# The gate sums of an output stage as two fp32r passes over a split operand, in place of one fp32 product

## The chip, the cores and the metric

The kernel runs on one core of a Trainium2 chip. The metric is the device time of one execution in microseconds. The core's engines are PE (TensorE, matrix products), DVE (VectorE), ACT (ScalarE), POOL (GpSimd) and SP (SyncE, here only a queue that issues DMAs). Each engine works through its own queue in order; semaphores tie the queues to each other.

## What is computed

One layer of a hybrid model (mLSTM and windowed attention side by side) for 512 latent tokens and 128 context tokens, with D = 2048. The change touches only the gate of the last step:

```
mod = silu(cvec) @ w_ada + b_ada                     # cvec: c for latent tokens, c_ctx for context tokens
shift, scale, gate = split(mod, 3)                   # gate: the last 2048 columns
...
merged = sigmoid(ga) * (y_a @ w_proj_a) + sigmoid(gb) * (y_b @ w_proj_b)
out = rmsnorm(merged @ w_out, norm_post_w)
return x + gate * out
```

`gate` is a row of 2048 numbers for each of the two token groups. In the kernel it is multiplied by `norm_post_w` first, and the product is wanted in all 128 partitions.

## The kernel before

The large products (`w_in`, `w_proj`, `w_out`) have fp32 operands and are made of fp32r products: each operand is split into a high part (a copy with the type fp32r, made by ACT) and a low part (operand minus high part, made by DVE), and PE adds high x high, high x low and low x high in PSUM. Weight halves arrive by SP's DMAs in `RAW` (four slots); `hi(...)` on ACT writes the high part `WH` and counts `hi_done`, `lo(...)` on DVE writes the low part `WL` and counts `lo_done`; PE counts `w_used`, which frees the slot.

The output stage computes `merged @ w_out` in 4 column blocks n of 512 columns, each from 8 weight pieces q. A piece has two row tiles of 128, so per piece there are 5 token blocks x 2 tiles x 3 products = 30 matmuls of 128x512 in PE's `out_products` (L2174). The activations' high and low parts are `XH` and `XL`; their low parts are written by DVE's `low_y` (L1674): `low_y(range(8), ...)`, and later `low_y(range(8, KT), ...)` for the upper eight tiles, which PE needs from q = 4 on.

The gate row is built before that. The array `GS` (128 partitions, two groups, 2048 columns) holds partial sums: partition p holds the part of `silu(cvec) @ w_ada` that comes from the rows of `w_ada` that lie in partition p. DVE adds to it with `gada_step` (L1702) and counts `gada_used`, 36 when all is added. To sum the 128 partitions and have the sum in each of them, PE multiplies `GS` by `ONES`, a 128x128 matrix of ones: `gate_product(j)` for eight pieces j of 512 columns (two groups x four). DVE's `gate_rows(j)` (L1760) takes each result out of PSUM, times `norm_post_w` (in `NPW`, which a DMA of POOL brings; its semaphore is `gs_in`), into `GW`, and counts `gw_done`.

The order is written out by hand. On PE, in block n = 0, the gate products follow the output matmuls of piece q by the table `GATES_AT = [(), (0,), (1,), (2,), (3,), (4, 5), (6, 7), ()]`: product 0 after q = 1, product 1 after q = 2, and so on, two each after q = 5 and q = 6. A product from 2 on waits for `gw_done` of the one two before it, since they share two PSUM banks. On DVE the order is: the low part of the weights of q = 2, `low_y(range(8, KT))`, and then

```
dve.wait_ge(gs_in, 16)
for q in range(2, 9):
    if q > 2:
        lo(0, 0, 2 * T_OUT + q)
    for j in GATES_AT[q - 1]:
        gate_rows(j)
```

On ACT, after the high parts of the activations, `hi` follows for the pieces q = 2 to 8 of this stage, each as soon as PE has freed its slot.

Of the kernel before, what the change touches and what calls it, by code (L numbers as in the profile page):

```python
# [7 lines left out]
F32 = mybir.dt.float32  # L8
# [5 lines left out]
P = 128  # L14
# [190 lines left out]
def hybrid_layer(nc, x_prompt, x_sample, cache_k, cache_v, state_C, state_n, state_m, c, c_ctx, w_ada, b_ada,  # L205
# [10 lines left out]
    with ExitStack() as ctx:  # L216
        def sb(name, shape, dt=F32):
            return ctx.enter_context(nc.sbuf_tensor(name, shape, dt))

        def sem(name):  # L220
            return ctx.enter_context(nc.semaphore(name))
# [17 lines left out]
        MODS = sb("MODS", [P, 32, 2])  # L239
        SCL = sb("SCL", [P, KT, 2])  # L240
        CS = sb("CS", [P, KT, 4], F32R)
        ONES = sb("ONES", [P, P])
        SS = sb("SS", [P, 5])
        RSTD = sb("RSTD", [P, 5])
        COLS = sb("COLS", [P, 5, 100])
# [16 lines left out]
        def work(n, shape=None, **kw):  # L262
# [94 lines left out]
        XRB = [XR[:, b, :] if b < 3 else RAW[:, 2 * (b - 3):2 * (b - 3) + 2, :].rearrange("p s n -> p (s n)")  # L357
               for b in range(5)]
        GS = WORK[:, xr_at:xr_at + 2 * D].rearrange("p (v n) -> p v n", v=2)
        NPW = WORK[:, xr_at + 2 * D:xr_at + 3 * D]  # L360
        AR = NPW.rearrange("p (s n) -> p s n", s=2)
        SSQ = work(20, "p (b n) -> p b n", b=5)
# [3 lines left out]


        rows_in, const_in, x_in, aconst_in = sem("rows_in"), sem("const_in"), [sem(f"x_in{b}") for b in range(5)], sem("aconst_in")
        m0_in, mnull = sem("m0_in"), sem("mnull")
        raw_in = [sem(f"raw_in{i}") for i in range(4)]  # L370
        gada_in = [sem(f"gada_in{i}") for i in range(2)]
        start_in = [sem(f"start_in{i}") for i in range(START_RAW)]
# [4 lines left out]
            sem(n) for n in ("silu_e", "silu_done", "rows_t", "vc_done", "cs_done"))  # L377
        ada_row, ada_t, ada_out = sem("ada_row"), sem("ada_t"), sem("ada_out")
        gada_used, gacc_init, gada_k = sem("gada_used"), sem("gacc_init"), sem("gada_k")
        gacc_zero, gs_in, ones_set = sem("gacc_zero"), sem("gs_in"), sem("ones_set")  # L380


        t_raw, t_hi, t_lo, s_ready = sem("t_raw"), sem("t_hi"), sem("t_lo"), sem("s_ready")
# [9 lines left out]
            sem(n) for n in ("scan_in", "scan_t", "scan_e", "scan_ln", "scan_rows", "scan_stored"))  # L393
        cols_psum, cols_done = sem("cols_psum"), sem("cols_done")

        pads_zero, att_in, att_vz, prep_psum, roped, kv_out, kvo_ready, ez_done = (
            sem(n) for n in ("pads_zero", "att_in", "att_vz", "prep_psum", "roped", "kv_out", "kvo_ready", "ez_done"))
        s_psum, neg_max, probs, probs_t, probs_t_sb, o_psum, o_ready, ot_psum, yb_done = (
            sem(n) for n in ("s_psum", "neg_max", "probs", "probs_t", "probs_t_sb", "o_psum", "o_ready", "ot_psum",
                             "yb_done"))  # L400

        ones_col, ml_in, ml_kv, ml_sv, ml_gates_in, ml_vt, ml_vt_sb, ml_s, ml_pre, ml_decay, ml_p, ml_sp, ml_pp, ml_w, ml_qs, ml_kw = (
            sem(n) for n in ("ones_col", "ml_in", "ml_kv", "ml_sv", "ml_gates_in", "ml_vt", "ml_vt_sb", "ml_s", "ml_pre", "ml_decay", "ml_p",
                             "ml_sp", "ml_pp", "ml_w", "ml_qs", "ml_kw"))
        ml_uf, ml_ufd, ml_ub, ml_ubd, ml_up, ml_upd, ml_cb, ml_cbd, ml_state_out = (
            sem(n) for n in ("ml_uf", "ml_ufd", "ml_ub", "ml_ubd", "ml_up", "ml_upd", "ml_cb", "ml_cbd", "ml_state_out"))
# [261 lines left out]
        def _(pool):  # L668
            chain = Chain(pool, pool_chain)

            nc.gpsimd.memset(HP[:, :], -0.5).then_inc(mnull, 1)

            for n, (s, used) in enumerate(((yb_done, 1), (kv_out, 16), (ml_ya, 1), (ml_state_out, 16),
                                           (merged, 1), (o_sq, 1), (gada_used, 4))):
# [6 lines left out]
                pool.wait_ge(out_ready, i + (t + 1))  # L681
                pool.dma_start(proj[bass.ds(row * P, P), :], OUTS[:, t % 2, :]).then_inc(spilled[t % 2], 16)

            nc.gpsimd.memset(ONES[:, :], 1.0).then_inc(ones_set, 1)

            chain.link(nc.gpsimd.memset(BIAS[0:36, :], 0.0))
            chain.link(nc.gpsimd.memset(M0R[0:36, :], 0.0))
# [4 lines left out]
            for r in range(2):  # L692
                pool.dma_start(M0R[32 * r:32 * r + 4, :],
                               state_m[0, 0, r].rearrange("(p o) -> p o", o=1)).then_inc(scan_in, 16)
            pool.wait_ge(mnull, 1)
            for b in range(5):
                pool.wait_ge(ms_done, b + 1)
                nc.gpsimd.tensor_tensor(RSTD[:, b:b + 1], SS[:, b:b + 1], HP[:, 0:1], ALU.pow).then_inc(rstd_done, 1)
# [40 lines left out]
            pool.wait_ge(cols_done, 1)  # L739
            pool.dma_start(AC, constants[:, C_PERM:C_END]).then_inc(aconst_in, 16)  # L740
            chain.link(nc.gpsimd.memset(KK[:, 0:P], 0.0))
            nc.gpsimd.memset(KK[:, P + LAT:2 * P + LAT], 0.0).then_inc(pads_zero, 1)
            for t in range(L1_TILES):
                if t == L1_TILES - 1:
                    pool.wait_ge(yb_done, 10 * KV_HEADS + 1)
                    pool.wait_ge(kv_out, 32 * KV_HEADS + 16)
                    nc.gpsimd.memset(VT[:, :, MD:MD + 1], 1.0).then_inc(ones_col, 1)
                spill(T_L1 + t, 0, RB_GA + t)

            def head_rows(rb, h):  # L750
# [25 lines left out]
            merge_gates(0, 0)  # L776
            merge_gates(1, 1)
            pool.wait_ge(ml_state_out, 128 * M_HEADS + 16)
            nc.gpsimd.memset(GS, 0.0).then_inc(gacc_zero, 1)
            pool.wait_ge(gacc_zero, 1)  # L780
            for v in range(2):
                pool.dma_start(GS[0:1, v, :], b_ada[0:1, 4096:6144]).then_inc(gacc_init, 16)
            with pool.Fori(1, 8) as i:
# [19 lines left out]
        def _(act):  # L803
# [288 lines left out]
            def out_square(n, b):  # L1092
# [30 lines left out]
        def _(dve):  # L1123
# [632 lines left out]
            def gate_rows(j):  # L1756
# [2 lines left out]
                cs = slice(512 * (j % 4), 512 * (j % 4) + 512)  # L1759
                V.tensor_tensor(GW[:, j // 4, cs], bank[5 + j % 2][:, :], NPW[:, cs], ALU.mult).then_inc(gw_done, 1)  # L1760

            dve.wait_ge(gs_in, 16)
            for q in range(2, 9):
                if q > 2:
                    lo(0, 0, 2 * T_OUT + q)
                for j in GATES_AT[q - 1]:
                    gate_rows(j)
            dve.wait_ge(gw_done, 8)
# [17 lines left out]
        def _(pe):  # L1786
# [184 lines left out]
            def prepare(kv):  # L1971

                pe.wait_ge(aconst_in, 16)
                pe.wait_ge(out_ready, T_L1)
                pe.wait_ge(pads_zero, 1)
                pe.wait_ge(att_in, 9 * 16 * kv + 9 * 16)
                pe.wait_ge(yb_done, 10 * kv + 1)
                for j, x in enumerate((KK[:, P:P + LAT], QT[:, 0, 0:LAT], QT[:, 1, 0:LAT])):
                    pe.matmul(ab[j][:, :], perm, x, start=True, stop=True)
                for b in range(5):  # L1980
                    transpose(ab[3][:, HD * b:HD * b + HD], VVT[0:HD, b * P:(b + 1) * P], HD)
                transpose(ab[3][:, 320:384], KK[0:HD, 768:896], HD)
                transpose(ab[3][:, 384:512], CKG).then_inc(prep_psum, 1)
# [80 lines left out]
            with pe.Fori(0, M_HEADS) as h:  # L2064
# [35 lines left out]
                for r in range(4 * L2_TILES):  # L2100
                    s, part = divmod(r, 2)
                    if r == 2:
                        token_major()
                    if r == 4:
                        pe.wait_ge(ml_vt_sb, h + 1)
                        pe.wait_ge(ml_in, 48 * h + 48)
                        for i in range(NB):
                            ins = key_query(ab[i], slice(i * P, (i + 1) * P), slice(0, LAT), LAT)
                        ins.then_inc(ml_s, 1)
                    if r == 7:  # L2110
                        pe.wait_ge(ones_col, 1)
                        pe.wait_ge(ml_sv, 96 * h + 96)
                        pe.wait_ge(ml_qs, h + 1)
                        pe.wait_ge(ml_pp, h + 1)
                        read_out(0).then_inc(ml_uf, 1)
                    if r == 9:
                        pe.wait_ge(ml_ufd, h + 1)
                        read_out(1).then_inc(ml_ub, 1)
                    if r == 10:
                        pe.wait_ge(ml_ubd, h + 1)  # L2120
                        for d in range(2):
                            pe.matmul(ab[d][:, 0:257], PP[:, d, :], VT[:, NB, :], start=True, stop=True)
                        state(0).then_inc(ml_up, 1)
# [64 lines left out]
            def gate_product(q):  # L2188
                if q >= 2:
                    pe.wait_ge(gw_done, q - 1)  # L2190

                pe.matmul(bank[5 + q % 2][:, :], ONES[:, :], GS[:, q // 4, 512 * (q % 4):512 * (q % 4) + 512],
                          start=True, stop=True).then_inc(gw_psum, 1)

            for n in range(4):
                for q in range(8 if n < 3 else 4):
# [5 lines left out]
                    ins.then_inc(w_used, 1)  # L2202
                    if n == 0:
                        if q == 1:
                            pe.wait_ge(ones_set, 1)
                            pe.wait_ge(gada_used, 36)
                        for j in GATES_AT[q]:
                            gate_product(j)
            for b in range(5):
# [41 lines left out]
```

## Time and profile before

| | us |
|---|---|
| median of 3 runs (lowest, highest) | 2060.58 (2058.68, 2060.62) |
| the profiled execution, its own time | 2061.41 |
| its span | 2059.8 |
| PE busy | 2015.0 (98%) |
| DVE busy | 1210.0 (59%) |
| ACT busy | 704.6 (34%) |
| POOL busy | 110.1 (5%) |

The span is that of the profiled execution from its first to its last instruction; its own time has 1.6 us around that. Busy time of PE counts matmul records, whose ends overlap the start of the next. A record's duration (390 to 400 ns for a 128x512 matmul) is therefore longer than the distance to the next one's start.

### The profile page before, as it was taken

Reading aid. Unit: us, or ns where it says so; the run is one execution under the profiler, and the core shown is the slowest. Engines: PE = TensorE matmul, PEld = TensorE weight load, DVE = VectorE, ACT = ScalarE, POOL = GpSimd, SP = SyncE. Lnnn points to the kernel's source line nnn. Section 1 sums busy time; section 2 is a strip of 40 time slices with the busy share of each in tenths; the row PEclk is TensorE's granted clock in tenths of the full one; section 3 lists DMA queues with packets and bytes.
Section 4 is the critical chain, followed back from the end, with each engine's and each line's share of the span. In section 5 each row is a group of like instructions: output and inputs, shape, how many; then the busy total and the mean of one; then the engine's idle time right before and its main releaser. Section 6 shows DMA issues by size and latency. Waiting matters only on the chain.

```text
span 2059.8 us, 33132 instructions
## 1 busy us (share of the span) xinstructions
PE 2015.0 (98%) x12802; PEld 1862.7 (90%) x12802; DVE 1210.0 (59%) x2077; ACT 704.6 (34%) x1048; POOL 110.1 (5%) x193
## 2 busy tenths in 40 slices
PE   6999999999999999999999999999999999999998
PEld 3579999999999999999899899989899999987886
DVE  5878866666666666644545543535454777772224
ACT  6764333333333333334434343223231422232221
POOL 1001000000000000000000000000000200000000
PEclk9999999999999999999999999999999999999999
DMA  9962343433333333352332314446253666643224
GB/s 342 345 196 86 102 118 108 122 108 113 107 107 107 111 115 115 106 164 61 87 92 56 103 55 132 93 128 171 73 140 81 212 210 188 188 155 124 80 77 158
DMA packets 295000, 269.40 MB, mean 131 GB/s; under 512 B 17904, under 2 KB 243944, under 8 KB 292880
## 3 DMA queue, kind: packets, MB, share of 16 engines
q1 hardware_dynamic: 282272, 214.74, 35.8%
q0 software_dynamic: 12656, 53.68, 7.3%
q8 instruction: 48, 0.79, 0.2%
q14 instruction: 24, 0.20, 0.0%
HBM read 230.55 MB, written 37.82 MB: 130 GB/s over the span
## 4 chain that ended last, share of the span: by engine, by line
PE 91%; DVE 4%; DMA 2%; issue 1%; ACT 1%; POOL 0%; SPq 0%; DVEq 0%; POOLq 0%; ACTq 0%
PE bank L1877 22%; PE bank L1957 11%; PE bank L1886 11%; PE bank L1950 10%; PE bank L1951 10%; PE bank L2174 10%; PE bank L1788 3%; PE bank L2025 2%; PE bank L1851 2%; PE bank L2088 2%; PE bank L1832 2%; PE bank L2079 1%; PE bank L2090 1%; PE bank L1995 1%; DMA Y<-in_x_sample_dram 1%
## 5 line engine op out<-in xcount | busy, mean ns | idle before, releaser
L1877 PE MATMUL bank<-XH,WH 128*128 128x320 f32 x1664 | 391.4, 316 | 1.5 <-issue 0.9
L1877 PE MATMUL bank<-XL,WH 128*128 128x320 f32 x1664 | 378.9, 309 | 0.0
L815 ACT ACTIVATE WH<-RAW 128x1024 fp32r<-128x1024 f32 x134 | 141.8, 1058 | 651.6 <-PE bank L1886 509.3
L931 ACT ACTIVATE WH<-RAW 128x1024 fp32r<-128x1024 f32 x176 | 186.5, 1060 | 347.2 <-PE bank L1957 275.2
L1332 DVE TENSOR_TENSOR WL<-RAW,WH 128x1024 fp32r<-128x1024 f32 x176 | 215.1, 1222 | 127.3 <-ACT WH L931 127.3
L1877 PEld LDWEIGHTS bank<-XH,WH 128*128 128x128 f32 x1664 | 276.1, 188 | 6.5 <-issue 4.1
L1877 PEld LDWEIGHTS bank<-XL,WH 128*128 128x128 f32 x1664 | 278.3, 188 | 0.0
L1886 PE MATMUL bank<-XH,WL 128*128 128x320 f32 x1664 | 266.2, 310 | 0.0
L1886 PEld LDWEIGHTS bank<-XH,WL 128*128 128x128 f32 x1664 | 248.2, 188 | 0.0
L1131 DVE TENSOR_TENSOR WL<-RAW,WH 128x1024 fp32r<-128x1024 f32 x132 | 160.8, 1220 | 140.5 <-ACT WH L815 136.2
L1951 PE MATMUL bank<-XL,WH 128*128 128x320 f32 x648 | 191.2, 309 | 0.0
L1950 PE MATMUL bank<-XH,WH 128*128 128x320 f32 x648 | 191.2, 309 | 0.0
L1376 DVE TENSOR_TENSOR OUTS<-bank,OUTS 128x320 f32<-128x320 f32 x189 | 90.3, 490 | 81.2 <-PE bank L1957 79.0
L1950 PE MATMUL bank<-TW,WH 128*128 128x320 f32 x432 | 127.6, 309 | 0.0
L1951 PE MATMUL bank<-TW,WH 128*128 128x320 f32 x432 | 127.5, 308 | 0.0
L1951 PE MATMUL bank<-TY,WH 128*128 128x320 f32 x432 | 127.4, 309 | 0.0
L1950 PE MATMUL bank<-TY,WH 128*128 128x320 f32 x432 | 127.4, 309 | 0.0
L1950 PEld LDWEIGHTS bank<-XH,WH 128*128 128x128 f32 x648 | 121.7, 188 | 0.0
L1951 PEld LDWEIGHTS bank<-XL,WH 128*128 128x128 f32 x648 | 121.6, 188 | 0.0
L2174 PE MATMUL bank<-WH,XH 128*128 128x512 f32 x300 | 119.5, 398 | 0.2 <-DVE WL L1131 0.2
L2174 PE MATMUL bank<-WH,XL 128*128 128x512 f32 x300 | 116.9, 390 | 0.0
L2174 PE MATMUL bank<-WL,XH 128*128 128x512 f32 x300 | 116.8, 389 | 0.0
(256 smaller groups left out, 3115.5 us busy)
## 6 DMA issues: line engine op xcount, KB each, us to landing
RAW<-in_w_in_dram SPq DMA_DIRECT2D x167, 512.0 KB, 3.8
WORK<-in_w_ada_dram SPq DMA_DIRECT2D x71, 512.0 KB, 5.0
proj_dram<-OUTS POOLq DMA_DIRECT2D x92, 320.0 KB, 2.5
RAW<-in_w_out_dram SPq DMA_DIRECT2D x32, 512.0 KB, 3.9
RAW<-in_w_ada_dram SPq DMA_DIRECT2D x25, 512.0 KB, 5.7
WORK<-proj_dram SPq DMA_DIRECT2D x20, 640.0 KB, 7.1
WORK<-proj_dram POOLq DMA_DIRECT2D x32, 320.0 KB, 3.3
RAW<-in_w_proj_a_dram SPq DMA_DIRECT2D x16, 512.0 KB, 4.9
```

Source lines behind the costliest of these rows:

```text
L815: nc.scalar.activation(WH[:, w_slot(gs), :], RAW[:, slot, :], ACT.Copy).then_inc(hi_done, 1)
L931: ins = nc.scalar.activation(WH[:, (j + p) % 2, :], pair_raw(j, p), ACT.Copy)
L1131: V.tensor_tensor(WL[:, w_slot(gs), :], RAW[:, gs % 4, :], WH[:, w_slot(gs), :].bitcast(F32), ALU.subtract).then_inc(lo_done, 1)
L1332: V.tensor_tensor(WL[:, w, :], pair_raw(j, p), WH[:, w, :].bitcast(F32), ALU.subtract)\
L1376: V.tensor_tensor(cols(*out), pair_bank(j, p)[:, 0:HALF_TOK], cols(*x), ALU.add).then_inc(done, n)
L1788: return pe.transpose(out, in_, ident[0:k, 0:k])
L1877: pe.matmul(banks[n][:, 0:HALF_TOK], wh[:, k, :], x[:, k0 + k, n * HALF_TOK:(n + 1) * HALF_TOK], start=(first and k == 0 and wi == 0), sto ...
L1886: ins = pe.matmul(banks[n][:, 0:HALF_TOK], wl[:, k, :], XH[:, k0 + k, n * HALF_TOK:(n + 1) * HALF_TOK], start=False, stop=(last and k == 7))
L1950: pe.matmul(out, wh[:, k, :], bh[:, k, :], start=(k == 0), stop=False)
L1951: pe.matmul(out, wh[:, k, :], bl[:, k, :], start=False, stop=False)
L1957: ins = pe.matmul(out, wl[:, k, :], bh[:, k, :], start=False, stop=(k == 7))
L2174: ins = pe.matmul(bank[(5 * n + b) % 8][:, :], x[:, kt, b * P:(b + 1) * P], w[:, k, :], start=(first and k == 0 and wi == 0), stop=(last a ...
```

## The change

`GS` is split as the operands of the large products are. ACT's new `gate_high(j)` copies a piece of `GS` into `GH` with the type fp32r and counts `gate_hi`. `GH` lies where `GW` lies; a piece of `GW` is written only after PE has used the piece of `GH`. DVE's new `gate_low(j)` writes `GL` = `GS` - `GH` over `GS` and counts `gate_lo`. `ONES` becomes fp32r. PE's `gate_product(j)` multiplies `ONES` by `GH` and by `GL` and adds the two in PSUM; it waits for `gate_lo` of its piece where the first one waited for `gada_used` before. Besides, five semaphores that each told of one memset on POOL (`mnull`, `ones_set`, `pads_zero`, `ones_col`, `gacc_zero`) become one, `filled`, which counts 1 to 5 in POOL's order.

```
-        ONES = sb("ONES", [P, P])
+        ONES = sb("ONES", [P, P], F32R)
...
+        GH = TW[:, 0:2 * D].rearrange("p (g n) -> p g n", g=2)
+        GL = TW[:, xr_at:xr_at + 2 * D].rearrange("p (v n) -> p v n", v=2)
...
-            nc.gpsimd.memset(ONES[:, :], 1.0).then_inc(ones_set, 1)
+            nc.gpsimd.memset(ONES[:, :].bitcast(F32), 1.0).then_inc(filled, 1)
...
+            def gate_high(j):
+
+                cs = slice(512 * (j % 4), 512 * (j % 4) + 512)
+                act.wait_ge(gada_used, 36)
+                nc.scalar.activation(GH[:, j // 4, cs], GS[:, j // 4, cs], ACT.Copy).then_inc(gate_hi, 1)
+
             for q in range(1, 8):
                 hi(0, 0, 2 * T_OUT + 1 + q)
+                for j in GATES_AT[q]:
+                    gate_high(j)
...
+            def gate_low(j):
+
+                dve.wait_ge(gate_hi, j + 1)
+                cs = slice(512 * (j % 4), 512 * (j % 4) + 512)
+                V.tensor_tensor(GL[:, j // 4, cs], GS[:, j // 4, cs], GH[:, j // 4, cs].bitcast(F32),
+                                ALU.subtract).then_inc(gate_lo, 1)
+
             dve.wait_ge(gs_in, 16)
             for q in range(2, 9):
                 if q > 2:
                     lo(0, 0, 2 * T_OUT + q)
+                for j in GATES_AT[q - 1]:
+                    gate_low(j)
                 for j in GATES_AT[q - 1]:
                     gate_rows(j)
...
-                pe.matmul(bank[5 + q % 2][:, :], ONES[:, :], GS[:, q // 4, 512 * (q % 4):512 * (q % 4) + 512],
-                          start=True, stop=True).then_inc(gw_psum, 1)
+                pe.wait_ge(gate_lo, q + 1)
+                for m, x in enumerate((GH, GL)):
+                    ins = pe.matmul(bank[5 + q % 2][:, :], ONES[:, :], x[:, q // 4, 512 * (q % 4):512 * (q % 4) + 512],
+                                    start=(m == 0), stop=(m == 1))
+                ins.then_inc(gw_psum, 1)
...
                         if q == 1:
-                            pe.wait_ge(ones_set, 1)
-                            pe.wait_ge(gada_used, 36)
+                            pe.wait_ge(filled, 2)
                         for j in GATES_AT[q]:
                             gate_product(j)
```

On PE, between the output matmuls of q = 1 and those of q = 2, there stood before:

```order
L2174 MATMUL bank<-WL,XH 128x512
L2174 MATMUL bank<-WH,XL 128x512
L2192 MATMUL bank<-WORK,ONES 128x512 [waits gada_used,ones_set]
L2174 MATMUL bank<-WH,XH 128x512 [waits m_lo,lo_done]
L2174 MATMUL bank<-WL,XH 128x512
```

and now:

```order
L2196 MATMUL bank<-WL,XH 128x512
L2196 MATMUL bank<-WH,XL 128x512
L2216 MATMUL bank<-TW,ONES 128x512 [waits gate_lo,filled]
L2216 MATMUL bank<-TW,ONES 128x512
L2196 MATMUL bank<-WH,XH 128x512 [waits m_lo,lo_done]
```

One product became two, and the first of them waits for DVE's `gate_lo`. `TW` is the fp32r name of the memory `WORK`.

On DVE, from the last `gada_step` through the first two gate products, there stood before:

```order
L1702 SCALAR_TENSOR_TENSOR WORK<-WORK,VC 128x512
L1131 TENSOR_TENSOR WL<-RAW,WH 128x1024 [waits hi_done]
L1674 TENSOR_TENSOR XL<-Y,XH 128x640 [waits m_hi] x8
L1760 TENSOR_TENSOR WORK<-bank,WORK 128x512 [waits gw_psum,gs_in,m_lo]
L1131 TENSOR_TENSOR WL<-RAW,WH 128x1024 [waits hi_done]
L1760 TENSOR_TENSOR WORK<-bank,WORK 128x512 [waits gw_psum]
```

and now:

```order
L1715 SCALAR_TENSOR_TENSOR WORK<-WORK,VC 128x512
L1144 TENSOR_TENSOR WL<-RAW,WH 128x1024 [waits hi_done]
L1687 TENSOR_TENSOR XL<-Y,XH 128x640 [waits m_hi] x8
L1779 TENSOR_TENSOR TW<-WORK,TW 128x512 [waits gate_hi,gs_in,m_lo]
L1773 TENSOR_TENSOR WORK<-bank,WORK 128x512 [waits gw_psum]
L1144 TENSOR_TENSOR WL<-RAW,WH 128x1024 [waits hi_done]
L1779 TENSOR_TENSOR TW<-WORK,TW 128x512 [waits gate_hi]
L1773 TENSOR_TENSOR WORK<-bank,WORK 128x512 [waits gw_psum]
```

`gate_low` (L1779) stands behind the eight `low_y` subtractions, ahead of each `gate_rows` (L1773).

## Rows read from the trace of the kernel before

**Rows 1.** The page's head: span, and busy time by engine.

```profile
span 2059.8 us, 33132 instructions
PE 2015.0 (98%) x12802; PEld 1862.7 (90%) x12802; DVE 1210.0 (59%) x2077; ACT 704.6 (34%) x1048; POOL 110.1 (5%) x193
```

**Rows 2.** The chain that ended last, output stage: start us, us, what.

```profile
1825.34 13.63 PE bank L2174 x60
1838.97 0.86 PE bank L2192 x2
1839.83 6.84 PE bank L2174 x30
...
1893.87 54.72 PE bank L2174 x240
```

**Rows 3.** Stretch: length, busy time by engine, granted clock, DMA share, GB/s.

```profile
1940.00:2030.00 90.00, 89.93 (x395) 73.80 (x394) 24.37 (x25) 22.81 (x36) 1.05 (x2) 1.00 0.24 73
```

**Rows 4.** Line 2192, all its matmuls: duration ns min/median/max, first and last start.

```profile
L2192 PE MATMUL bank<-WORK,ONES x16: 590/591/592, 1838.8 to 1879.5; 128*128 128x512 f32 x16
```

**Rows 5.** DVE in order of time: start us, us, [idle before].

```profile
1836.65 1.22 DVE L1131 TENSOR_TENSOR WL<-RAW,WH 128x1024 fp32r<-128x1024 f32 x1
1837.79 5.97 DVE L1674 TENSOR_TENSOR XL<-Y,XH 128x640 fp32r<-128x640 f32 x8
1843.79 0.69 DVE L1760 TENSOR_TENSOR WORK<-bank,WORK 128x512 f32<-128x512 f32 x1
1844.40 1.22 DVE L1131 TENSOR_TENSOR WL<-RAW,WH 128x1024 fp32r<-128x1024 f32 x1
1847.57 0.69 DVE L1760 TENSOR_TENSOR WORK<-bank,WORK 128x512 f32<-128x512 f32 x1 [1.96 <-PE bank L2192]
```

**Rows 6.** ACT in order of time.

```profile
1835.13 1.05 ACT L815 ACTIVATE WH<-RAW 128x1024 fp32r<-128x1024 f32 x1
1839.07 1.06 ACT L815 ACTIVATE WH<-RAW 128x1024 fp32r<-128x1024 f32 x1 [2.89 <-PE bank L2174]
```

**Rows 7.** POOL's issue of the norm weights, and its size and us to landing.

```profile
1837.03 0.54 POOL L790 DMA_DIRECT2D WORK<-in_norm_post_w_dram  x1 [35.29 <-DVE WORK L1702]
...
WORK<-in_norm_post_w_dram POOLq DMA_DIRECT2D x1, 1024.0 KB, 4.9
```

**Rows 8.** PE's restart behind a DVE instruction, in order of time.

```profile
1892.59 1.23 DVE L1131 TENSOR_TENSOR WL<-RAW,WH 128x1024 fp32r<-128x1024 f32 x1 [2.49 <-ACT WH L815]
...
1893.87 0.50 PE L2174 MATMUL bank<-WH,XH 128*128 128x512 f32 x1 [0.16 <-DVE WL L1131]
...
1894.20 0.40 PE L2174 MATMUL bank<-WL,XH 128*128 128x512 f32 x1
```

**Rows 9.** PE in order of time, near the start of the kernel.

```profile
18.31 0.59 PE L1832 MATMUL bank<-WH,CS 128*4 128x512 f32 x1 [3.89 <-DVE WL L1149]
18.69 0.63 PE L1832 MATMUL bank<-WL,CS 128*4 128x512 f32 x1
19.12 0.63 PE L1832 MATMUL bank<-WH,CS 128*4 128x512 f32 x1
...
30.53 0.59 PE L1832 MATMUL bank<-XH,CS 128*4 128x512 f32 x1 [2.35 <-DVE XL L1149]
```

**Rows 10.** Stretches of 1 us, columns as in rows 3 (clock third from the end).

```profile
16.00:17.00 1.00, 0.00 (x0) 0.00 (x0) 0.15 (x1) 0.99 (x2) 0.56 (x1) 0.78 0.95 393
23.00:24.00 1.00, 1.00 (x5) 0.36 (x4) 0.41 (x1) 1.00 (x3) 0.00 (x0) 0.81 1.02 434
30.00:31.00 1.00, 0.47 (x2) 0.17 (x3) 1.00 (x2) 1.00 (x2) 1.00 (x1) 0.60 1.06 412
33.00:34.00 1.00, 1.00 (x9) 1.00 (x8) 0.03 (x1) 0.60 (x1) 0.00 (x0) 0.69 1.06 412
2051.00:2052.00 1.00, 0.25 (x2) 0.00 (x0) 0.00 (x0) 0.69 (x2) 0.00 (x0) 1.00 0.93 393
2054.00:2055.00 1.00, 0.00 (x0) 0.00 (x0) 1.00 (x2) 0.00 (x0) 0.00 (x0) 0.65 0.00 0
```

More of the change, by code:

```diff
@@ L368, in hybrid_layer @@
         rows_in, const_in, x_in, aconst_in = sem("rows_in"), sem("const_in"), [sem(f"x_in{b}") for b in range(5)], sem("aconst_in")
-        m0_in, mnull = sem("m0_in"), sem("mnull")
+        m0_in, filled = sem("m0_in"), sem("filled")
         raw_in = [sem(f"raw_in{i}") for i in range(4)]
@@ L379, in hybrid_layer @@
         gada_used, gacc_init, gada_k = sem("gada_used"), sem("gacc_init"), sem("gada_k")
-        gacc_zero, gs_in, ones_set = sem("gacc_zero"), sem("gs_in"), sem("ones_set")
+        gs_in = sem("gs_in")
+        gate_hi, gate_lo = sem("gate_hi"), sem("gate_lo")
         t_raw, t_hi, t_lo, s_ready = sem("t_raw"), sem("t_hi"), sem("t_lo"), sem("s_ready")
@@ L394, in hybrid_layer @@
         cols_psum, cols_done = sem("cols_psum"), sem("cols_done")
-        pads_zero, att_in, att_vz, prep_psum, roped, kv_out, kvo_ready, ez_done = (
-            sem(n) for n in ("pads_zero", "att_in", "att_vz", "prep_psum", "roped", "kv_out", "kvo_ready", "ez_done"))
+        att_in, att_vz, prep_psum, roped, kv_out, kvo_ready, ez_done = (
+            sem(n) for n in ("att_in", "att_vz", "prep_psum", "roped", "kv_out", "kvo_ready", "ez_done"))
         s_psum, neg_max, probs, probs_t, probs_t_sb, o_psum, o_ready, ot_psum, yb_done = (
@@ L400, in hybrid_layer @@
                              "yb_done"))
-        ones_col, ml_in, ml_kv, ml_sv, ml_gates_in, ml_vt, ml_vt_sb, ml_s, ml_pre, ml_decay, ml_p, ml_sp, ml_pp, ml_w, ml_qs, ml_kw = (
-            sem(n) for n in ("ones_col", "ml_in", "ml_kv", "ml_sv", "ml_gates_in", "ml_vt", "ml_vt_sb", "ml_s", "ml_pre", "ml_decay", "ml_p",
+        ml_in, ml_kv, ml_sv, ml_gates_in, ml_vt, ml_vt_sb, ml_s, ml_pre, ml_decay, ml_p, ml_sp, ml_pp, ml_w, ml_qs, ml_kw = (
+            sem(n) for n in ("ml_in", "ml_kv", "ml_sv", "ml_gates_in", "ml_vt", "ml_vt_sb", "ml_s", "ml_pre", "ml_decay", "ml_p",
                              "ml_sp", "ml_pp", "ml_w", "ml_qs", "ml_kw"))
@@ L669, in _ @@
             chain = Chain(pool, pool_chain)
-            nc.gpsimd.memset(HP[:, :], -0.5).then_inc(mnull, 1)
+            nc.gpsimd.memset(HP[:, :], -0.5).then_inc(filled, 1)
             for n, (s, used) in enumerate(((yb_done, 1), (kv_out, 16), (ml_ya, 1), (ml_state_out, 16),
@@ L694, in _ @@
                                state_m[0, 0, r].rearrange("(p o) -> p o", o=1)).then_inc(scan_in, 16)
-            pool.wait_ge(mnull, 1)
+            pool.wait_ge(filled, 1)
             for b in range(5):
@@ L741, in _ @@
             chain.link(nc.gpsimd.memset(KK[:, 0:P], 0.0))
-            nc.gpsimd.memset(KK[:, P + LAT:2 * P + LAT], 0.0).then_inc(pads_zero, 1)
+            nc.gpsimd.memset(KK[:, P + LAT:2 * P + LAT], 0.0).then_inc(filled, 1)
             for t in range(L1_TILES):
@@ L746, in _ @@
                     pool.wait_ge(kv_out, 32 * KV_HEADS + 16)
-                    nc.gpsimd.memset(VT[:, :, MD:MD + 1], 1.0).then_inc(ones_col, 1)
+                    nc.gpsimd.memset(VT[:, :, MD:MD + 1], 1.0).then_inc(filled, 1)
                 spill(T_L1 + t, 0, RB_GA + t)
@@ L778, in _ @@
             pool.wait_ge(ml_state_out, 128 * M_HEADS + 16)
-            nc.gpsimd.memset(GS, 0.0).then_inc(gacc_zero, 1)
-            pool.wait_ge(gacc_zero, 1)
+            nc.gpsimd.memset(GS, 0.0).then_inc(filled, 1)
+            pool.wait_ge(filled, 5)
             for v in range(2):
@@ L1974, in prepare @@
                 pe.wait_ge(out_ready, T_L1)
-                pe.wait_ge(pads_zero, 1)
+                pe.wait_ge(filled, 3)
                 pe.wait_ge(att_in, 9 * 16 * kv + 9 * 16)
@@ L2110, in _ @@
                     if r == 7:
-                        pe.wait_ge(ones_col, 1)
+                        pe.wait_ge(filled, 4)
                         pe.wait_ge(ml_sv, 96 * h + 96)
```

## The prediction

> **What bounds the kernel now.** I read the page's head first, then the chain of waits in the output stage, then each engine's rows in order of time around the first gate product. The head shows PE busy 98% of a span of 2059.8 us [rows 1]. The chain through the output stage is PE alone: 60 matmuls in 13.63 us, a gate product of 0.86 us, 30 matmuls in 6.84 us, and so on, up to a block of 240 in 54.72 us, which is 0.228 us each [rows 2]. Later, in 1940 to 2030 us, PE is busy 89.93 of 90 us [rows 3]. So every microsecond that PE loses at a gate product is in the end time, and every one saved there comes off it. There is no later wait of PE in which a delay could vanish.
>
> **What it removes.** A gate product is one fp32 product in the program and two matmul records of 591 ns on the chip, 16 for 8 products [rows 4]. What counts is not that latency but what the chain gives to it: 0.86 us, the distance from the end of one run of 30 to the start of the next [rows 2]. Now it is two fp32r passes of the same shape (128x128 weights, 512 columns) as the output matmuls, at 0.228 us each, 0.456 us. Saved: 0.404 us each, 8 times, **3.23 us**. Bounds: 0 if the pair keeps its 0.86 us, 3.23 if it behaves like its neighbours. I take 3.23, since both passes have the form of the 240 matmuls.
>
> On this term a page of the Trainium skill gives another figure. "TensorE: Matmul & The Clock Gate", section "Back-to-back issue gap", puts a warm matmul of N columns at N/2.4 + 2.5 ns, 216 ns for 512. By it two passes take 0.432 us and the saving is an estimated 3.4 us, not 3.2; the row of 0.228 us decides here.
>
> **What it adds on ACT and DVE.** Eight ACT copies of 128x512 (`gate_high`) and eight DVE subtractions of the same size (`gate_low`). The wider 128x1024 copy takes 1.06 us on ACT [rows 6], so each takes less than that. ACT idles 2.89 us ahead of 1839.07 [rows 6] and DVE 1.96 us ahead of 1847.57 [rows 5], so the work itself is hidden, from the second product on. The subtraction I price at 0.69 us, the record of the 128x512 DVE product at 1843.79. Bounds: 0.61 (half of the 1.22 us at 1024 columns) and 0.75 (an eighth of the 5.97 us that eight at 640 columns take) [rows 5].
>
> **The first gate product.** This is where the sum is decided. PE now waits for `gate_low(0)`. Today PE starts product 0 at 1838.97 by the chain [rows 2], and it needs nothing of DVE's recent work: DVE is in the middle of `low_y(range(8, KT))`, 5.97 us from 1837.79, and takes up `gate_rows(0)` only at 1843.79 [rows 5]. The result of the product lies unused for about 4 us. After the change `gate_low(0)` stands in DVE's queue exactly where `gate_rows(0)` stands now, behind all eight subtractions of `low_y`, and PE's queue is in order, so all of the q = 2 matmuls stand behind the wait. Are its other inputs there by then? `gate_high(0)` stands behind an ACT copy that ends at 1836.19 [rows 6] and waits for the last `gada_step`, done when DVE goes on at 1836.65 [rows 5]; with at most 1.06 us it ends by 1837.8. The norm weights (`gs_in`) are issued at 1837.03 and land after 4.9 us, at 1841.9 [rows 7]. So low_y is last.
>
> `gate_low(0)` runs 1843.79 to 1844.48. PE starts 0.05 us behind the end of a DVE instruction that it waits for (1892.59 + 1.23 = 1893.82, PE at 1893.87), and its first matmul after such a wait is followed by the next after 0.33 us and not 0.228 [rows 8]. So PE goes on at 1844.53, which is 5.56 us after 1838.97, and loses 0.10 more: 5.66 us, **5.7 us**.
>
> What is late next: `gate_rows(0)` comes after the product, at about 1845.3, and the weight subtraction behind it, now at 1844.40 [rows 5], starts at about 1846.0 and ends by 1847.3. PE wants that weight (of q = 3) only after the run of 30 and product 1, at 1844.5 + 0.6 + 6.84 + 0.46 = 1852.4. The cover is 5 us, so it costs nothing. `gate_low(1)` follows it and ends by 1848, 3.9 us ahead of product 1. From there each round gives DVE 0.69 + 1.22 + 0.69 us (2.6; 4.0 in the two rounds with two products) in a period of 7.3 us or more. A cover gone would cost its excess in each of the rounds. The renamed semaphores (`filled` with counts 1 to 5) count memsets of one engine in its own order; they cost nothing.
>
> **The clock.** A PE that has been busy without a break now stands still for 5.6 us. What this trace shows of that: PE is quiet for 3.89 us ahead of 18.31, from 14.42, and for 2.35 us ahead of 30.53, from 28.18 [rows 9]. In the first case the granted clock falls in 16 to 17 us (mean 0.78, between 1.00 and 0.50, so at 16.56) and rises in 23 to 24 (0.81, at 23.38), 6.8 us later; in the second it falls at 30.20 and rises at 33.62, after 3.4 us; at the end PE stops at 2051.25 and the clock falls at 2054.30, 3.05 us on [rows 10]. In the low stretch matmuls of 512 columns start every 0.43 us (18.69 to 19.12) [rows 9], in place of 0.228: the 1.2 GHz level, at which 0.47 of the time is lost. The stop here is 5.6 us long, longer than either of the quiet times that PE came back from, so I expect the fall. Falling 2.0 to 3.05 us into the stop, the low clock starts at 1841.0 to 1842.0. The long low stretch of 6.8 us is the one in which PE came back 1.75 us after the fall, the short one that in which it came back after 0.33 us. Here it comes back after 2.5 to 3.5 us, so the long one is nearest: low until 1847.8 to 1848.8, 3.3 to 4.3 us of which PE works. Cost 0.47 times that, 1.5 to 2.0; a later fall would move it up. With the short stretch it is 0 to 0.4. Bounds: 0 and 0.47 x 6.8 = 3.2. I take **1.7 us**.
>
> The Trainium skill has a rule that speaks against this change in the same sense: "TensorE: Matmul & The Clock Gate", section "What's actually happening", says that the throttled state is the default and that activity releases it. Its section "Terms" prices a throttled stretch at its time x (1 - K/N), here half: an estimate of 1.7 to 2.2 us for 3.3 to 4.3 us. By it the sum would be 0.2 us above mine.
>
> **The sum.** 5.7 - 3.2 + 1.7 = **+4.2 us**. The profiled execution took 2061.41 us around its span of 2059.8, 0.83 above the median of the three runs, 2060.58. On its own time the sum gives 2065.6, on the median **2064.8**, 0.20% above. That is just where a measurement of this kernel begins to tell a change from none (0.2%, 4.1 us).
>
> **The rivals.**
> 1. *The stop costs no clock*, because the clock holds, or is back before PE is. For it: PE was dense before, and the only such stop in the trace lets it hold 3.05 us. Against: the stop is 2.5 us longer than that. +5.7 - 3.2 = +2.5, 2063.1 us: no change that can be told. Chance 10%.
> 2. *The gain wins*: faster. The mechanism is the order on DVE: if `gate_low(0)` comes less than 3.2 us after PE wants it, the eight cheaper products win. It would have to end by about 1842.1 and so start by 1841.4, 2.4 us before `low_y` ends. If PE met no wait at all it is -3.2, 2057.4 us. Against: DVE's rows run without a gap from 1836.65 to 1843.79 and nothing in the change shortens them. 3%.
> 3. *The pair of passes doesn't cost less than the one product*, from a price of changing operands or kinds that today hides in the 0.86. Then only wait and clock are left, +7.4, 2068.0 us. Against: neighbours of the same form at 0.228. 3%.
> 4. *Other products wait too*, since DVE or ACT is late in later rounds: from the point at which 3.9 us of cover are used up. One microsecond in each of seven rounds gives +11, 2072 us. 2%.
> 5. *What is forecast*, the stop with its clock: 82%, of itself 2063.4 to 2066.6 by the bounds of the clock term and the spread of the three runs, with a little over half above 2064.7.
>
> **How the numbers follow.** Slower by over 0.2%: 0.45 of case 5's 0.82, and cases 3 and 4, 0.50. Within 0.2%: 0.37 of case 5, and case 1, 0.47. Faster: 0.03. The range takes in case 1 from below (2063.1, less a microsecond for the spread of the runs) and the upper clock bound (+5.7, 2066.3, and as much again above): 2062.2 to 2067.2.
>
> **What the changed profile would show.** One stop of PE ahead of the first gate product, 5.5 to 5.8 us, put down to DVE's subtraction, and no other ahead of a gate product. The stretches between runs of 30 at 0.46 us in place of 0.86. The granted clock at 0.5 for some microseconds from about 1842, and the first matmuls after the stop 0.43 us apart. PE busy throughout from then on. The prediction is wrong if the stop is shorter, the clock stays at 1.00, or the pair keeps 0.86.

## The result, and the profile after

The changed kernel takes 2066.05 us (median of 15 runs, 2062.91 to 2068.02), the kernel before 2060.89 us (15 runs, 2058.68 to 2062.74). The ratio is 1.0022, with a 95% interval from 1.0015 to 1.0030: slower by 0.22%, 4.5 us by the ratio. The forecast was +4.2 us and 2064.8 us, in a range of 2062.2 to 2067.2.

The chain that ended last in the changed kernel, in the output stage (start us, us, what), as in [rows 2]:

```profile
1843.58 0.70 DVE TW L1779
1844.28 0.14 issue
1844.42 1.19 PE bank L2216 x2
1845.61 8.66 PE bank L2196 x30
1854.27 0.46 PE bank L2216 x2
1854.72 6.82 PE bank L2196 x30
...
1876.09 0.93 PE bank L2216 x4
...
1898.53 54.71 PE bank L2196 x240
```

A gate product (L2216) now takes 0.46 us between two runs of 30, not 0.86 [rows 2]; two take 0.93. The first one is the exception: it and the run behind it take 1.19 + 8.66 us, where 0.46 + 6.84 would do, and ahead of it the chain leaves PE and goes to DVE's `gate_low` (L1779). The 0.14 us of issue is the time from the end of `gate_low(0)` to PE's restart.

PE in order of time around the stop (a bracket is the engine's idle time and what ended it):

```profile
1838.36 0.39 PE L2196 MATMUL bank<-WH,XL 128*128 128x512 f32 x1
1844.42 1.19 PE L2216 MATMUL bank<-TW,ONES 128*128 128x512 f32 x2 [5.67 <-DVE TW L1779]
1845.41 0.63 PE L2196 MATMUL bank<-WH,XH 128*128 128x512 f32 x1
...
1848.82 0.63 PE L2196 MATMUL bank<-WH,XL 128*128 128x512 f32 x1
1849.25 0.47 PE L2196 MATMUL bank<-WH,XH 128*128 128x512 f32 x1
1849.56 0.40 PE L2196 MATMUL bank<-WL,XH 128*128 128x512 f32 x1
1849.79 0.39 PE L2196 MATMUL bank<-WH,XL 128*128 128x512 f32 x1
```

PE stands still for 5.67 us. Behind it records are 0.63 us long and 0.43 us apart until 1849.25, then 0.39 long and 0.23 apart.

DVE in order of time, against [rows 5]:

```profile
1837.57 5.97 DVE L1687 TENSOR_TENSOR XL<-Y,XH 128x640 fp32r<-128x640 f32 x8
1843.58 0.69 DVE L1779 TENSOR_TENSOR TW<-WORK,TW 128x512 fp32r<-128x512 f32 x1
1845.65 0.69 DVE L1773 TENSOR_TENSOR WORK<-bank,WORK 128x512 f32<-128x512 f32 x1 [1.38 <-PE bank L2216]
1846.25 1.22 DVE L1144 TENSOR_TENSOR WL<-RAW,WH 128x1024 fp32r<-128x1024 f32 x1
1847.39 0.69 DVE L1779 TENSOR_TENSOR TW<-WORK,TW 128x512 fp32r<-128x512 f32 x1
```

The eight subtractions of `low_y` take the same 5.97 us; `gate_low(0)` follows them directly, and PE goes on when it is done. Its other two inputs were there long before:

```profile
1836.56 0.63 ACT L1112 ACTIVATE TW<-WORK 128x512 fp32r<-128x512 f32 x1 [0.60 <-DVE WORK L1715]
...
1836.82 0.54 POOL L795 DMA_DIRECT2D WORK<-in_norm_post_w_dram  x1 [35.30 <-DVE WORK L1715]
```

ACT's `gate_high(0)` (L1112) is done at 1837.19. The DMA of the norm weights is issued at 1836.82 and lands 4.8 us later, at 1841.6, 1.9 us before `low_y` ends. In the second round `gate_low(1)` ends at 1848.08, 6.2 us ahead of its product.

The granted clock (third number from the end), in stretches of 1 us:

```profile
1841.00:1842.00 1.00, 0.00 (x0) 0.00 (x0) 1.00 (x3) 0.00 (x0) 0.00 (x0) 1.00 0.98 381
1842.00:1843.00 1.00, 0.00 (x0) 0.00 (x0) 1.00 (x3) 0.00 (x0) 0.00 (x0) 0.80 0.34 131
1843.00:1844.00 1.00, 0.00 (x0) 0.00 (x0) 0.96 (x2) 0.00 (x0) 0.00 (x0) 0.50 0.00 0
...
1849.00:1850.00 1.00, 1.00 (x5) 0.80 (x4) 0.00 (x0) 0.00 (x0) 0.00 (x0) 0.79 0.91 252
1850.00:1851.00 1.00, 1.00 (x6) 0.82 (x5) 0.00 (x0) 0.00 (x0) 0.00 (x0) 1.00 0.50 191
```

It falls to the 1.2 GHz level at 1842.60 (mean 0.80 over that microsecond), 3.85 us into the stop, and is back at 2.4 GHz at 1849.42. PE works 5.0 us at the low level.

To compare runs I use the **length of the stage**: from the first output matmul to the matmul at which PE begins the second weight piece of block n = 1, which in every profiled execution is marked by a wait for DVE's weight subtraction. In the kernel before it is 1893.87 [rows 8] minus 1825.18, 68.69 us. In the changed one it is 1898.53 minus 1824.96, 73.57 us, +4.88.

```profile
1824.96 0.39 PE L2196 MATMUL bank<-WH,XH 128*128 128x512 f32 x1
...
1898.53 0.50 PE L2196 MATMUL bank<-WH,XH 128*128 128x512 f32 x1 [0.16 <-DVE WL L1144]
```

The spans differ by 2064.5 - 2059.8 = 4.7 us, so the whole difference lies in this stage, and none in what precedes it, such as the renamed semaphores.

### The profile page after: what moved, and what is told of

Read it like the earlier page. It is cut to its first block, busy times and chain, and to the rows that moved or that the text cites. A ratio compares the mean times of both kernels' runs of the same rounds, so it can differ in the third digit from the quotient of the medians.

```text
span 2064.5 us, 33154 instructions
## 1 busy us (share of the span) xinstructions
PE 2014.0 (98%) x12802; PEld 1864.2 (90%) x12802; DVE 1215.1 (59%) x2085; ACT 708.6 (34%) x1056; POOL 109.7 (5%) x193
## 4 chain that ended last, share of the span: by engine, by line
PE 90%; DVE 5%; DMA 2%; issue 1%; ACT 1%; SPq 0%; POOL 0%; DVEq 0%; POOLq 0%; ACTq 0%
PE bank L1899 22%; PE bank L1908 11%; PE bank L1979 11%; PE bank L1972 10%; PE bank L1973 10%; PE bank L2196 9%; PE bank L1810 3%; PE bank L2047 2%; PE bank L1873 2%; PE bank L2110 2%; PE bank L1854 2%; PE bank L2101 1%; PE bank L2112 1%; PE bank L2017 1%; DMA Y<-in_x_sample_dram 1%
```

## The experiments

Stage lengths come from one profiled execution each, ratios from timed runs against the kernel before on the same chip.

| run | stage us | against before | stop of PE us | ratio, 95% interval |
|---|---|---|---|---|
| before | 68.69 | | 0 | |
| changed | 73.57 | +4.88 | 5.67 | 1.0022, 1.0015 to 1.0030 |
| changed, second execution (e6) | 73.00 | +4.31 | 5.7 | |
| changed, third execution (e10) | 73.68 | +4.99 | 5.7 | |
| e1_products_later | 65.32 | -3.37 | 0 | 0.9984, 0.9975 to 0.9993 |
| e2_wait_alone | 76.04 | +7.35 | 4.94 | 1.0039, 1.0026 to 1.0053 |
| e3_stop_filled | 71.23 | +2.54 | 0.60 | 1.0014, 1.0005 to 1.0023 |
| e4_low_first | 66.24 | -2.45 | 0.60 | 0.9993, 0.9984 to 1.0002 |
| e5_two_low_first | 65.78 | -2.91 | 0.17 | 0.9994, 0.9985 to 1.0003 |
| e7_high_pass_alone | 63.45 | -5.24 | 0 | 0.9978, 0.9969 to 0.9988 |
| e8_stop_half_filled | 72.77 | +4.08 | 3.07 | 1.0023, 1.0012 to 1.0034 |
| e9_fp32_later | 68.62 | -0.07 | 0 | 1.0003, 0.9994 to 1.0012 |

### The gate products in another place (e1_products_later)

```
-GATES_AT = [(), (0,), (1,), (2,), (3,), (4, 5), (6, 7), ()]
+GATES_AT = [(), (), (), (0, 1), (2, 3), (4, 5), (6, 7), ()]
```

> The changed kernel with its gate products two pieces later: products 0 and 1 after q = 3, then two each after q = 4, 5 and 6. Theory A (the loss is the place of product 0 ahead of DVE's low_y, with the stop and its low clock behind it): DVE has written gate_low(0) and (1) before PE asks, no stop, clock 1.00 throughout, and only the saving of 8 x 0.40 us is left: -3.2 us against the kernel before, about 0.9984 of it, and each pair of products takes 0.93 us between the runs of 30. Theory B (the split operand costs PE something of its own wherever it stands, as changed operands or kinds of product): it stays slower than before, by 1 to 5 us, with stretches of PE that are slow with no stop ahead of them.

Theory A held. The chain of this run:

```profile
1825.49 27.23 PE bank L2196 x120
1852.71 0.93 PE bank L2216 x4
1853.64 6.82 PE bank L2196 x30
```

PE runs through 120 matmuls with no gate product and no stop; a pair of products takes 0.93 us, and the granted clock is 1.00 throughout the stretch. The ratio of 0.9984 is what 3.2 us come to. So nothing in the split operand is slow by itself (theory B falls); it was the place of product 0. This kernel beats both the kernel before and the changed one.

### The control for it (e9_fp32_later)

The same table in the kernel before, with its fp32 products.

> The kernel before, with its fp32 products, in the places of e1_products_later (two each after q = 3, 4, 5 and 6). It is the control for that run. Theory A: the kernel before has no stop there, so moving its products changes nothing: the stage keeps its 68.7 us, each pair of products 1.72 us, and the time is that of the kernel before within 0.1%. Then all of the gain of e1_products_later is the cheaper pair. Rival F: part of that gain comes from the new places (fewer gaps in the order, one round less on DVE), and this one is faster than the kernel before by 1 us or more as well.

```profile
1828.43 27.23 PE bank L2174 x120
1855.65 1.72 PE bank L2192 x4
```

The stage keeps its length within 0.07 us and the time is the same. The place brings nothing in itself; all of e1's gain is the pair of passes at 0.93 us in place of 1.72. Rival F falls.

### The wait alone, with nothing split (e2_wait_alone)

In the kernel before:

```
                 if q >= 2:
                     pe.wait_ge(gw_done, q - 1)
+                if q == 0:
+                    pe.wait_ge(m_lo, KT)
```

> The kernel before, with its fp32 gate products, and one wait more: product 0 waits for the last low_y subtraction on DVE (m_lo at 16). Nothing is split. Theory A: PE stops from 1838.8 to about 1843.8, 4.9 us, by the DVE rows of before; the clock falls 2 to 3.9 us into it and costs 1.5 to 2.5 us of the matmuls behind it; nothing is saved: +6.5 to +7.5 us against the kernel before (1.0032 to 1.0036). Theory B (the low clock and the slow matmuls come from the fp32r products on the split operand, not from the stop): only the stop, +4.9 us, and the clock stays at 1.00.

```profile
1839.64 0.39 PE L2174 MATMUL bank<-WH,XL 128*128 128x512 f32 x1
1844.96 2.04 PE L2194 MATMUL bank<-WORK,ONES 128*128 128x512 f32 x2 [4.94 <-DVE XL L1674]
1846.02 1.42 PE L2174 MATMUL bank<-WH,XH 128*128 128x512 f32 x1
1847.23 0.63 PE L2174 MATMUL bank<-WL,XH 128*128 128x512 f32 x1
```

The granted clock at its fall:

```profile
1842.00:1843.00 1.00, 0.00 (x0) 0.00 (x0) 1.00 (x2) 0.00 (x0) 0.00 (x0) 0.89 0.89 356
```

The stop is 4.94 us, the clock falls, and the first product and the run behind it take 2.04 + 8.08 us in this run's chain in place of 0.86 + 6.84: 2.42 us lost. 4.94 + 2.42 = 7.36, and the stage is 7.35 us longer. The fp32 products, untouched, see the same slow matmuls behind the stop. So both terms of the loss belong to the wait, neither to the split.

### The stop filled with work (e3_stop_filled, e8_stop_half_filled)

e3, on PE; e8 has `range(11)` in place of `range(22)`:

```
                 if q >= 2:
                     pe.wait_ge(gw_done, q - 1)
 
+                if q == 0:
+                    for _ in range(22):
+                        pe.matmul(bank[7][:, :], ONES[:, :], XH[:, 0, 0:512], start=True, stop=True)
                 pe.wait_ge(gate_lo, q + 1)
```

> The changed kernel with 22 matmuls of ONES by a tile of XH into the unused bank 7 ahead of product 0, 5.0 us of work that PE does in the time in which it would stand still; their result is used by nothing. Theory A (part of the loss, 2.4 us, is the clock, which falls since PE stands still): the wait behind them is about 0.6 us, product 0 begins where it does in the changed kernel, the clock stays at 1.00, and the kernel is 2.4 us faster than the changed one, +2.4 us against the kernel before (1.0012). Theory C (the clock falls for a reason that has nothing to do with the stop, or the matmuls behind the stop are slow for another reason): as slow as the changed kernel, +4.9 us.

> As e3_stop_filled with 11 matmuls in place of 22: 2.5 us of the time are filled and PE stands still for about 3.2 us. It tells whether a stop of this length costs clock. In the changed kernel the clock fell 3.85 us into the stop, at the end of the kernel before it fell 3.05 us after PE's end. Theory A1 (a stop of 3.2 us is short enough): clock 1.00 and +2.5 us against the kernel before, as with 22. Theory A2 (it isn't): the clock falls shortly before PE goes on, or behind it, and stays at 0.50 for 3.4 or 6.8 us: 1.6 to 3.2 us more, +4 to +5.7 us against the kernel before. I lean to A2, 6 to 4, since 2.35 us of quiet were enough near the start of the kernel before.

With 22 matmuls, the chain, and the granted clock from 1840 to 1848:

```profile
1844.63 0.74 PE bank L2219 x2
1845.37 6.85 PE bank L2196 x30
```

```profile
1840.00:1848.00 8.00, 7.40 (x33) 5.76 (x32) 6.96 (x10) 0.72 (x2) 0.00 (x0) 1.00 0.34 137
```

PE still cannot pass `gate_low(0)` and goes on at the same point of DVE's work, but the clock stays at 1.00 and the run behind it takes 6.85 us, not 8.66. The stage is 2.34 us shorter than the changed kernel's, +2.54 us against before, where 2.4 was expected. Theory C falls. What is left of the loss is in the main the stop less the saving, 5.7 - 3.2 = 2.5.

This run also prices the restart of PE by itself, since the clock is whole: the first product and the run take 0.74 + 6.85 us, 0.29 more than 0.46 + 6.84. The same price shows behind the short waits of e4 (0.25) and e5 (0.27) further down, so a restart costs about 0.27 us beside the stop.

With 11 matmuls the stop is 3.07 us:

```profile
1845.91 0.73 PE L2219 MATMUL bank<-TW,ONES 128*128 128x512 f32 x2 [3.07 <-DVE TW L1779]
```

The granted clock in the run with 11:

```profile
1845.00:1846.00 1.00, 0.09 (x1) 0.09 (x1) 0.82 (x2) 0.00 (x0) 0.00 (x0) 1.00 0.00 0
1846.00:1847.00 1.00, 1.00 (x4) 0.82 (x5) 0.33 (x1) 0.00 (x0) 0.00 (x0) 0.75 0.00 0
...
1849.00:1850.00 1.00, 1.00 (x4) 0.81 (x3) 0.10 (x1) 0.00 (x0) 0.00 (x0) 0.54 0.44 33
```

A2 held in this profiled execution. The clock is still 1.00 when PE goes on at 1845.91; it falls at 1846.50, 3.66 us after PE had stopped and 0.6 us after it had gone on, and stays low until 1849.92, 3.4 us. All of that is working time of PE, so a stop of little more than half the length still costs 1.86 us beside itself (0.73 + 8.43 in its chain, against 0.46 + 6.84), 0.27 of it for the restart and 1.59 for the clock. That other executions of e8 see the fall too is likely and not shown: the timed ratios, 1.0023 for e8 and 1.0014 for e3, have intervals that overlap.

### The subtraction ahead of low_y (e4_low_first, e5_two_low_first)

On DVE:

```
             lo(0, 0, 2 * T_OUT + 2)
+            gate_low(0)
             low_y(range(8, KT), m_hi, m_lo)
             dve.wait_ge(m_lo, KT)
...
                 for j in GATES_AT[q - 1]:
-                    gate_low(j)
+                    if j > 0:
+                        gate_low(j)
```

The definition of `gate_low` moves up with it. e5 has `gate_low(1)` behind the `dve.wait_ge(m_lo, KT)` as well, and `if j > 1`.

> The changed kernel with gate_low(0) taken ahead of low_y(range(8, KT)) on DVE; gate_low(1) to (7) stay where they are. Theory A: gate_low(0) runs at 1837.8 to 1838.5 and product 0 meets no stop. Product 1 is then wanted at 1838.9 + 0.46 + 6.84 = 1846.2, but gate_low(1) comes behind low_y (to 1844.4), gate_rows(0) and the weight subtraction, and ends at about 1847.7: a stop of about 1.5 us ahead of product 1, in which the clock may hold, as it does in the three quiet times of 0.99 to 1.19 us near the start of the kernel before. -3.2 + 1.5 = -1.7 us against the kernel before (0.9992). Rival D (product 0 waits for ACT's copy or for the norm weights and not for low_y): the stop ahead of product 0 stays, at 3 us or more, and the kernel stays slower than before.

> As e4_low_first, and gate_low(1) right behind low_y, ahead of gate_rows(0). Theory A: gate_low(1) ends at about 1845.1, a microsecond before product 1 is wanted (1846.2), no product waits, the clock stays at 1.00: -3.2 us against the kernel before (0.9984), the same as with the products two pieces later. Rival E (moving the subtractions forward delays something else on DVE, the upper low parts of the activations or the weights' low part, by as much as it saves): PE stops at q = 3 or q = 4 for 0.5 us or more, and the gain is smaller than 2.7 us.

The stop ahead of product 0 is gone in both, so ACT's copy did not hold it. These two runs do not clear the norm weights, since `gate_low(0)` now stands ahead of DVE's wait for them (`gs_in`) as well; what clears them is the changed kernel's own trace, where they land 1.9 us before `low_y` ends, and `gate_low(0)` begins 0.04 us after that end. So rival D falls. In e4 the first stop stands ahead of product 1:

```profile
1848.35 0.73 PE L2218 MATMUL bank<-TW,ONES 128*128 128x512 f32 x2 [0.60 <-DVE TW L1746]
```

It is 0.60 us, not 1.5, and the clock stays at 1.00. `gate_low(1)` ended 21.65 us into the stage, where the expectation counted on 22.5: the three DVE instructions behind `low_y` add 2.46 us, not the 3.3 allowed for them. Their durations in [rows 5] add up to 2.6 us (0.69 + 1.22 + 0.69), and each starts a little before the one ahead has ended; the other 0.7 us of the expectation has no source. In e5 no gate product waits. Instead PE waits at q = 3 for the weights' low part:

```profile
1846.23 0.50 PE L2199 MATMUL bank<-WH,XH 128*128 128x512 f32 x1 [0.17 <-DVE WL L1144]
```

The run behind it takes 7.09 us in the chain and not 6.82. That is rival E, at 0.4 us of the 3.4 that e1 gained: less than the 0.5 named for that rival, but it is why e5's stage is 0.46 us longer than e1's. Its timed ratio, 0.9994, is nearer to no change than the stage says (0.9986), and its interval takes in both; the single times of one kernel spread over 2 to 5 us, and the timed runs can't rank e1, e4 and e5. The stages can.

### One pass alone (e7_high_pass_alone)

```
-                for m, x in enumerate((GH, GL)):
+                for m, x in enumerate((GH,)):
...
-                                    start=(m == 0), stop=(m == 1))
+                                    start=True, stop=True)
```

> The kernel of e1_products_later with the pass over the low part left out of each gate product (GH alone is multiplied, so the gate sums lack the low part of the operand). It prices one pass where PE never waits. Theory A: 0.23 us a pass, so the stretches between the runs of 30 fall from 0.93 to 0.46 us for two products, and the kernel is 8 x 0.228 = 1.8 us faster than e1_products_later, -5.0 us against the kernel before (0.9976). Rival: a product has a fixed price beside its passes, from the change of operands: then a product of one pass costs more than half of one of two, 0.3 us or more.

```profile
1853.64 0.46 PE bank L2216 x2
1854.10 6.82 PE bank L2196 x30
```

Two products of one pass take 0.46 us, against 0.93 with two passes. A pass costs 0.23 us and a product nothing beside its passes. The stage is 1.87 us shorter than e1's, 8 x 0.234.

### The changed kernel again (e6_changed_again, e10_changed_third)

> The changed kernel once more, one look. The stop of PE ahead of product 0 is one of DVE's order and is 5.5 to 5.8 us again. Where in it the clock falls is not fixed by the program: theory A has it fall 2 to 4 us into the stop, and the loss behind it between 1.5 and 3 us, so that the span moves by up to 1.5 us between looks with nothing else changed.

> The changed kernel, a third look. Stop 5.7 us again. In the first two looks the clock fell 3.85 and 3.3 us into the stop, and rose 5.0 and 4.1 us after PE had gone on, for 2.45 and 1.9 us of loss. Theory A: loss again 0.47 times the time at the low clock after the restart, between 1.5 and 3 us.

The expectation of e10 has the second execution wrong: there the clock fell 2.65 us into the stop, not 3.3, and rose 3.8 us after PE had gone on, not 4.1. The table sets the executions side by side, with e2 and e8. Loss is what the first product and the run behind it take beyond 0.46 + 6.84 (for e2 beyond 0.86 + 6.84). The last two columns compare the loss without the restart's 0.27 us with 0.47 of the time that PE works at the low clock.

| run | stop | clock falls after PE's stop by | clock low for | of it PE works | loss | less 0.27 | 0.47 x PE's low time |
|---|---|---|---|---|---|---|---|
| changed | 5.67 | 3.85 | 6.8 | 5.0 | 2.55 | 2.28 | 2.35 |
| second execution | 5.7 | 2.65 | 6.8 | 3.8 | 1.99 | 1.72 | 1.79 |
| third execution | 5.7 | 4.06 | 6.8 | 5.2 | 2.65 | 2.38 | 2.44 |
| e2_wait_alone | 4.94 | 2.75 | 6.8 | 4.6 | 2.42 | 2.15 | 2.16 |
| e8_stop_half_filled | 3.07 | 3.66 | 3.4 | 3.4 | 1.86 | 1.59 | 1.60 |

The last two columns agree within 0.07 us in all five. So a restart and the low clock account for the loss to within that.

The stop is the same in all three executions of the changed kernel, and the moment of the fall is not. The fall and the chain of the third:

```profile
1844.00:1845.00 1.00, 0.00 (x0) 0.00 (x0) 1.00 (x2) 0.00 (x0) 0.00 (x0) 0.64 0.00 0
...
1845.89 1.19 PE bank L2216 x2
1847.08 8.76 PE bank L2196 x30
```

and of the second:

```profile
1842.00:1843.00 1.00, 0.00 (x0) 0.00 (x0) 1.00 (x2) 0.00 (x0) 0.00 (x0) 0.83 0.89 356
...
1845.68 1.19 PE bank L2216 x2
1846.87 8.10 PE bank L2196 x30
```

## Why the prediction held, and where it was off

**The saving.** Predicted 3.23 us, 0.404 per product. The chains give 0.86 before and 0.46 after, e9 and e1 give 1.72 and 0.93 for a pair, and the stages of e9 and e1 differ by 3.30. Right. The Trainium skill, "FP8 and Floating Point Precision", section "TensorE Precision Notes", says that true fp32 takes four passes through the array. By that rule the change goes from four passes to two; the trace is near it, as 0.86 us is 3.8 of the fp32r passes of 0.228 us. The other rule that the prediction weighed, 216 ns for a matmul of 512 columns from the Trainium skill, "TensorE: Matmul & The Clock Gate", section "Back-to-back issue gap", would have two passes at 0.432; e7 measures 0.23 for one, the row of before and not the page's number.

**The stop.** Predicted at 5.56 us, measured 5.67. The 0.1 us is PE's restart, 0.14 us behind the end of `gate_low(0)` where the prediction took 0.05 from [rows 8]. Its cause, `gate_low(0)` behind all of `low_y` on DVE with PE's queue in order behind it, is shown from three sides: taking the product away from there (e1) or the subtraction (e4) removes it, and the same wait without the split (e2) makes it.

**The restart.** Predicted 0.10 us, measured 0.25 to 0.29 with the clock whole (e3, e4, e5). The missing 0.16 is in the prediction's start: it measured the stop from the chain's 1838.97, which is where the record ahead ends, while the record of product 0 starts at 1838.8 [rows 4]. In a dense stream a record starts before the one ahead has ended, and behind a stop that overlap is gone.

**What is late next.** `gate_rows(0)` was expected at 1845.3 and came at 1845.65, the weight subtraction behind it ended at 1847.47 (1847.3 expected), `gate_low(1)` at 1848.08 (by 1848). No other gate product waited, in any of the three executions. The costs put at nothing were nothing: `gate_high(0)` took 0.63 us on ACT and was over before `low_y` began.

**The clock.** The mechanism was right: a stop of that length costs the 2.4 GHz level, and the matmuls behind it start 0.43 us apart. The term was too small. Predicted 1.7 us (1.5 to 2.0, with bounds of 0 and 3.2); measured 2.28, 1.72 and 2.38 in three executions, with the restart's 0.27 taken off. The failed step is the time of the fall. I took 2.0 to 3.05 us into the stop, from two gaps near the start of the kernel, and from its end; here it was 3.85, 2.65 and 4.06. Since the clock stayed low for the 6.8 us that I had chosen, each later fall moved low time from the stop into PE's work, as the prediction said that it would. The trace of before had a third gap with a fall, which the prediction left out (PE in order of time, then the granted clock):

```profile
65.04 3.24 PE L1832 MATMUL bank<-TY,CS 128*4 128x512 f32 x8 [1.96 <-DVE TY L1149]
...
64.00:65.00 1.00, 0.00 (x0) 0.00 (x0) 0.90 (x1) 1.00 (x3) 0.00 (x0) 0.67 1.04 405
```

PE stops at 63.08 and the clock falls at 64.34, 1.26 us on. With it the range of falls seen was 1.3 to 3.05 us, a sign that a narrow range for this term was not founded. It would not have given the 3.85.

**The sum.** 5.67 + 0.27 + 2.28 - 3.23 = +4.99 from the terms. The stage shows +4.88; the rest is five runs of 30 that take 6.82 and not 6.84 us. Against the predicted +4.2 that is 0.7 us more: about 0.6 in the clock, 0.2 in the restart and 0.1 in the stop, less 0.1 in those runs. All three misses have the same sign. Timed, the ratio gives +4.5 (3.1 to 6.2), which holds both the forecast and the stages of the three executions (+4.3 to +5.0). The change is slower by just over the 0.2% that the chances were set against; they had 50% there and 47% within it, so the forecast did not decide between the two.

**The rivals.** The stop without its clock is what e3 made by force, +2.54 us against the 2.5 given for it. The gain that wins is e1: -3.37 in the stage, against -3.2; the condition named for it, `gate_low(0)` less than 3.2 us after PE wants it, is met there by moving the want and not the subtraction. That the pair doesn't cost less is ruled out by e1 with e9, and later waits were not seen.

## What to carry to other kernels

Before a cheaper operation is paid for with a preparation on another engine, look where the preparation stands in that engine's queue against the moment at which the bounding engine asks: here 3.2 us of cheaper products cost 5.7 us of standing still, and the result that the products made was not wanted for another 4 us anyway. One line of a table that moves the consumer turns the same change from +0.22% to -0.16%. Moving the preparation took 2.5 and 2.9 us off the stage of before, but the timed runs do not tell these two from no change. And a stop of a dense PE costs more than its length: price in the restart, about 0.27 us here, and the low clock behind it, about 0.47 of the time that PE then works at 1.2 GHz, and don't expect a shorter stop to be free.

## What the runs showed of the hardware

**The clock can fall after PE has gone on.** In e8 the stop was 3.07 us and the clock was still whole at its end; it fell 0.6 us later and stayed low for 3.4 us. The Trainium skill, "TensorE: Matmul & The Clock Gate", section "Why this matters for your kernels", advises against idle gaps of PE between bursts of matmuls. The runs agree, and show how little the loss shrinks with the gap: 1.86 us for a stop of 3.07, 2.0 to 2.7 us for 5.7. Stops of 0.60 us (e3, e4) left the clock at 1.00.

**A restart has a price of its own.** With the clock whole it is 0.25 to 0.29 us (e3, e4, e5), and PE begins 0.04 us behind the end of the DVE instruction it waits for (also in e8). In the four executions in which the clock was low at the restart (the changed kernel three times, e2) PE begins 0.14 us behind it.

**The moment of the fall is not fixed by the program.** With the stop at the same place of the same kernel, it came 2.65, 3.85 and 4.06 us after PE's stop, which alone moves the time by 0.7 us from one execution to the next.

**Where the spread of the times comes from is open.** The first output matmul starts anywhere from 1824.53 to 1828.27 us in the twelve profiled executions, although no kernel here differs ahead of it in what PE computes. That is most of the 2 to 5 us by which times of one kernel differ, and it arises before the stage; no run here went after its cause. One lead is on record: of the 27 timed runs of the kernel before that stand beside e1 to e4, the 10 with a mean granted clock of 0.997 have a median of 2060.4 us, the 17 with a lower one 2062.9. The timed runs do not tell where in the kernel their low clock lies.
